# Moving the scan of the decays and four small operations inside the recurrence of a streaming encoder step

### What does this kernel compute?

```python
def step(S, inp):                      # one token; S is a 64 x 64 state for each head
    r_t, w_t, k_t, v_t, a_t, b_t = inp
    sa = jnp.einsum('bhij,bhj->bhi', S, a_t)
    S = S * w_t[:, :, None, :] + sa[..., None] * b_t[:, :, None, :] + v_t[..., None] * k_t[:, :, None, :]
    y = jnp.einsum('bhij,bhj->bhi', S, r_t)
    return S, y
...
w_log = -jax.nn.softplus(-(w0 + jnp.tanh(xw @ w1) @ w2)) - 0.5
decay = jnp.exp(-jnp.exp(w_log))       # w; exp(w_log) is exp(-0.5) * sigmoid(...)
kk = kk / jnp.maximum(jnp.sqrt(jnp.sum(kk * kk, axis=-1, keepdims=True)), 1e-12)
k = k * (1.0 + (a - 1.0) * k_a)        # the gate of k
y, S = wkv7_scan(r, decay, k, v, -kk, kk * a, S0)
```

### What was edited?

The scan becomes a function of its own; VectorE issues it ahead of the state update of slot 5 rather than behind it, and in the first pass ahead of the loop. Four times a round, the scaling of the state by its decay goes from VectorE to ScalarE. The gate of k (gate times k_a plus 1 - k_a) goes from GpSimd to ScalarE in slot 6, with GpSimd waiting for it. Two of the three pieces of `decays` that VectorE copied are written by ScalarE's exponentials, which read the sums themselves; the three exponentials stand ahead of the one that overwrites the sums, with a wait between. GpSimd spreads v over the streams in slot 9 rather than slot 6.

```diff
--- before.py
+++ after.py
@@ -1252,6 +1252,7 @@
         mixes_used(dve)
         dve_keys(dve, 0)
         dve_halve(dve, 0, chain)
+        dve_scan(dve, 0, chain)
         for k in range(7):
             dve_prepare(dve, 0, k, chain)
         dve_norms(dve, 0)
@@ -1761,7 +1762,15 @@
 
     def act_states(act, f, k):
         for step, n in STEPS[k]:
-            if step == "u":
+            if step == "pre":
+                if n == 0:
+                    act.wait_ge(S("state_zeroed"), f + 1)
+                    if f:
+                        emptied(act, ("state", f - 1, NPT - 1))
+                else:
+                    emptied(act, ("state", f, n - 1))
+                act.activation(state_d[:, :, :], state_p[:, :, :], ACT.Copy, scale=decays[:, f % 3, n:n + 1]).then_inc(S("state_scaled"), 1)
+            elif step == "u":
                 bank = filled(act, ("u", f, n))
                 if n:
                     filled(act, ("y", f, n - 1))
@@ -1785,14 +1794,22 @@
                 read(act.activation(k_t[:, f, TP:T], ps[:, bank, 0:P], ACT.Copy), ("s_out", f))
 
     def act_prepare(act, f, k, chain):
+        if k == 6:
+
+            act.wait_ge(S("kk_a_made"), f + 1)
+            act.activation(gate_a[:, :], gate_a[:, :], ACT.Identity, scale=col("k_a", f), bias=one_minus_ka[:, f:f + 1]) \
+               .then_inc(S("gate_k_made"), 1)
         if k == 8:
 
             act.wait_ge(S("sums_made"), f + 1)
             filled(act, ("ss", f))
             act.activation(e_neg[:, :], c_mid[:, :], ACT.Exp, scale=GAMMA)
+            act.activation(decays[:, f % 3, NPT - 1:NPT], c_mid[:, TP - 1:TP], ACT.Exp, scale=-GAMMA)
+            act.activation(decays[:, f % 3, NPT:], c_mid[:, TP + TS - 1:T:TS], ACT.Exp, scale=-GAMMA)
+            act.activation(decays[:, f % 3, 0:NPT - 1], decays[:, f % 3, 0:NPT - 1], ACT.Exp, scale=-GAMMA).then_inc(S("decays_read"), 1)
+            act.wait_ge(S("decays_read"), f + 1)
             act.activation(c_mid[:, :], c_mid[:, :], ACT.Exp, scale=-GAMMA)
-            act.activation(c_sum[:, :], c_sum[:, :], ACT.Exp, scale=-GAMMA)
-            act.activation(decays[:, f % 3, :], decays[:, f % 3, :], ACT.Exp, scale=-GAMMA).then_inc(S("decays_made"), 1)
+            act.activation(c_sum[:, :], c_sum[:, :], ACT.Exp, scale=-GAMMA).then_inc(S("decays_made"), 1)
 
     def pool_rec(pool, i, chain):
         for k in range(SLOTS):
@@ -1802,7 +1819,7 @@
                 if i - 1:
                     pool.wait_ge(S("state_p_stored"), 32 * (i - 1))
                 pool.memset(state_p[:, :, :], 0.0).then_inc(S("state_zeroed"), 1)
-            if tile_of(i - 1) and k == 6:
+            if tile_of(i - 1) and k == 9:
 
                 f = i - 1
                 if f:
@@ -1847,8 +1864,7 @@
             pool.wait_ge(S("kk_normed"), f + 1)
             pool.wait_ge(S("gate_a_made"), f + 1)
             pool.tensor_tensor(tmp_q[:, :], kk[:, :], gate_a[:, :], MUL).then_inc(S("kk_a_made"), 1)
-            pool.wait_ge(S("kk_a_made"), f + 1)
-            chain(pool.tensor_scalar(gate_a[:, :], gate_a[:, :], col("k_a", f), one_minus_ka[:, f:f + 1], MUL, ADD))
+            pool.wait_ge(S("gate_k_made"), f + 1)
             pool.tensor_tensor(k_t[:, f, :], k_t[:, f, :], gate_a[:, :], MUL).then_inc(S("k_made"), 1)
         elif k == 9:
 
@@ -1880,6 +1896,8 @@
                     dve_centre(dve, i - 2, chain)
                 elif k == 3:
                     dve_variance(dve, i - 2)
+            if tile_of(i + 1) and k == 5:
+                dve_scan(dve, i + 1, chain)
             if tile_of(i - 1):
                 dve_states(dve, i - 1, k, chain)
             if tile_of(i - 2) and k == 8:
@@ -1985,15 +2003,16 @@
                                    ps[:, bank, :].rearrange("p (k q t) -> p k q t", k=2, q=2),
                                    gram_masks("mask_p" if u < NPT else "mask_s"), MUL), key)
 
+    def dve_scan(dve, f, chain):
+
+        chain.wait()
+        if f:
+            dve.wait_ge(S("r_made"), 2 * f)
+        chain.mark(dve.tensor_tensor_scan(c_sum[:, :], tab("keep"), sig_w[:, :], 0.0, MUL, ADD))
+
     def dve_prepare(dve, f, k, chain):
 
-        if k == 5:
-
-            chain.wait()
-            if f:
-                dve.wait_ge(S("r_made"), 2 * f)
-            chain.mark(dve.tensor_tensor_scan(c_sum[:, :], tab("keep"), sig_w[:, :], 0.0, MUL, ADD))
-        elif k == 6:
+        if k == 6:
             chain.wait()
             mid = c_sum[:, HD - 1:TP:P]
             dve.tensor_tensor(c_mid[:, 0:TP].rearrange("p (n t) -> p n t", n=NPT), c_sum[:, 0:TP].rearrange("p (n t) -> p n t", n=NPT),
@@ -2003,9 +2022,7 @@
 
             d = decays[:, f % 3, :]
             chain.wait()
-            dve.tensor_tensor(d[:, 0:NPT - 1], c_mid[:, P - 1:TP - P:P], c_sum[:, P + HD - 1:TP:P], ADD)
-            dve.tensor_copy(d[:, NPT - 1:NPT], c_mid[:, TP - 1:TP])
-            chain(dve.tensor_copy(d[:, NPT:], c_mid[:, TP + TS - 1:T:TS]))
+            chain(dve.tensor_tensor(d[:, 0:NPT - 1], c_mid[:, P - 1:TP - P:P], c_sum[:, P + HD - 1:TP:P], ADD))
             dve.tensor_tensor(c_sum[:, :], c_mid[:, :], sig_w[:, :], SUB).then_inc(S("sums_made"), 1)
         elif k == 10:
 
@@ -2057,14 +2074,9 @@
                 if n:
                     filled(dve, ("u", f, n - 1))
                 read(dve.tensor_copy(u_pre[:, :, :], ps[:, bank, 0:P].rearrange("p (h i) -> p h i", h=2)), ("pre", f, n))
-                if n == 0:
-                    dve.wait_ge(S("state_zeroed"), f + 1)
-                else:
-                    emptied(dve, ("state", f, n - 1))
-                chain.mark(dve.tensor_scalar(state_d[:, :, :], state_p[:, :, :], decays[:, f % 3, n:n + 1], None, MUL))
             elif step == "out":
                 bank = filled(dve, ("state", f, n))
-                chain.wait()
+                dve.wait_ge(S("state_scaled"), NPT * f + n + 1)
                 filled(dve, ("y", f, n))
                 for hh in range(2):
                     rows = slice(hh * HD, (hh + 1) * HD)
```

### What did one profiled run look like?

How to read it: one execution, slowest core, us unless ns; L and a number is a source line. 1 busy time by engine, 2 the same in 40 slices (tenths; PEclk the granted TensorE clock), 3 DMA queues, 4 the chain that set the end, 5 groups by cost and what they waited for, 6 DMA issues and landing times.

```text
span 2030.0 us, 37267 instructions
## 1 busy us (share of the span) xinstructions
PE 1930.5 (95%) x15616; PEld 1831.6 (90%) x15616; DVE 1015.0 (50%) x1820; ACT 760.6 (37%) x1332; POOL 160.8 (8%) x167
## 2 busy tenths in 40 slices
PE   4999888999999999999999999999999999999996
PEld 4999767877778999999999999996689999999996
DVE  7844356777764666332233354176856533233334
ACT  5844255545534243221122233236844322112221
POOL 0000223223330000000000000002300000000000
PEclk9999989989989999999999999999999999999998
DMA  4111000000001212212211122326521221222121
GB/s 173 68 63 50 11 1 15 16 15 16 14 14 61 109 69 84 84 63 71 97 63 68 65 97 84 124 99 268 208 80 63 89 79 63 82 85 70 61 65 65
DMA packets 30470, 150.70 MB, mean 74 GB/s; under 512 B 4801, under 2 KB 7617, under 8 KB 18017
## 3 DMA queue, kind: packets, MB, share of 16 engines
q1 hardware_dynamic: 30304, 148.32, 21.1%
HBM read 137.84 MB, written 10.47 MB: 73 GB/s over the span
## 4 chain that ended last, share of the span: by engine, by line
PE 85%; DVE 8%; issue 4%; ACT 2%; DMA 1%; SPq 0%; DVEq 0%; POOL 0%; ACTq 0%; POOLq 0%
PE ps L682 20%; PE ps L684 20%; PE ps L683 20%; PE ps L1502 3%; PE ps L774 2%; PE ps L776 2%; PE ps L775 2%; PE ps L1487 1%; DVE gram L1984 1%; PE ps L1464 1%; PE ps L2181 1%; PE ps L1420 1%; PE ps L1426 1%; PE ps L1383 1%; PE ps L1533 1%
## 5 line engine op out<-in xcount | busy, mean ns | idle before, releaser
L682 PE MATMUL ps<-x_hi,w_hi 128*128 128x320 f32 x2192 | 680.7, 311 | 15.4 <-DVE x_lo L832 14.4
L684 PE MATMUL ps<-x_hi,w_lo 128*128 128x320 f32 x2192 | 678.1, 309 | 0.0
L683 PE MATMUL ps<-x_lo,w_hi 128*128 128x320 f32 x2064 | 638.6, 309 | 0.0
L677 DVE TENSOR_TENSOR w_lo<-raw,w_hi 128x2048 fp32r<-128x2048 f32 (+3 forms) x109 | 227.4, 2086 | 486.0 <-ACT w_hi L670 485.9
L682 PEld LDWEIGHTS ps<-x_hi,w_hi 128*128 128x128 f32 x2192 | 413.4, 189 | 18.2 <-issue 16.2
L684 PEld LDWEIGHTS ps<-x_hi,w_lo 128*128 128x128 f32 x2192 | 413.4, 189 | 0.0
L683 PEld LDWEIGHTS ps<-x_lo,w_hi 128*128 128x128 f32 x2064 | 389.4, 189 | 0.2
L670 ACT ACTIVATE w_hi<-raw 128x2048 fp32r<-128x2048 f32 (+3 forms) x109 | 190.2, 1745 | 490.9 <-PE ps L684 490.9
L682 PE MATMUL ps<-hid_hi,w_hi 128*128 128x320 f32 x704 | 217.5, 309 | 0.0
L684 PE MATMUL ps<-hid_hi,w_lo 128*128 128x320 f32 x704 | 217.5, 309 | 0.0
L683 PE MATMUL ps<-hid_lo,w_hi 128*128 128x320 f32 x704 | 217.5, 309 | 0.0
(11 more groups left out here) (265 smaller groups left out, 2788.4 us busy)
## 6 DMA issues: line engine op xcount, KB each, us to landing
raw<-in_w_gate SPq DMA_DIRECT2D x22, 1024.0 KB, 4.8
raw<-in_w_up SPq DMA_DIRECT2D x22, 1024.0 KB, 4.8
raw<-in_w_down SPq DMA_DIRECT2D x16, 768.0 KB, 4.3
raw<-in_w_down SPq DMA_DIRECT2D x16, 640.0 KB, 3.9
raw<-in_w_kv SPq DMA_DIRECT2D x8, 1024.0 KB, 4.7
past_k<-in_past_k SPq DMA_DIRECT2D x8, 1024.0 KB, 7.4
past_v<-in_past_v SPq DMA_DIRECT2D x8, 1024.0 KB, 5.2
raw<-in_w_r SPq DMA_DIRECT2D x4, 1024.0 KB, 6.9
```

What stands on the lines that cost most here:

```text
L677: dve.tensor_tensor(w_lo[:, slot, 0:n], raw[:, slot, 0:n], w_hi[:, slot, 0:n].bitcast(F32), SUB) \
L682: pe.matmul(out, w, x, start=start, stop=False)
L683: pe.matmul(out, w, xl, start=False, stop=False)
L684: return pe.matmul(out, wl, x, start=False, stop=stop)
```

### How long did it take before?

| | before |
|---|---|
| median of 3 runs | 2038.03 us (2036.87 to 2040.02) |
| profiled execution, its time | 2031.74 us |
| span in the profile | 2030.0 us |
| PE busy | 1930.5 us, 95% |
| VectorE (DVE) busy | 1015.0 us, 50% |
| ScalarE (ACT) busy | 760.6 us, 37% |
| GpSimd (POOL) busy | 160.8 us, 8% |
| mean granted TensorE clock | 0.984 of full speed |
| scans (L1995) | 8, of 1477 to 2129 ns |
| scalings of the state (L2064) | 32, of 275 to 1230 ns |

### What was expected?

The prediction took VectorE to set TensorE's pace in slots 5 to 8 of a round. From 2038 us it took 11 us for waits and 4 us for clock: 2023 us, range 2012 to 2034.

### Faster or slower?

The edit saved 0.69% of the run time.

| | before | after |
|---|---|---|
| median | 2038.03 us (2029.96 to 2040.02, 5 runs) | 2019.85 us (2014.56 to 2021.76, 5 runs) |
| ratio of the times | | 0.9931, 95% interval 0.9909 to 0.9954 |
| profiled execution, its time and span | 2031.74, 2030.0 us | 2014.56, 2012.8 us |
| mean granted TensorE clock there | 0.984 | 0.991 |

The change made the kernel faster by 0.5 to 0.9%. The medians lie 18.2 us apart; the ratio stands for 14 us. The difference between the two lies within the spread of the kernel before: its five runs reach from 2029.96 to 2040.02 us, and a later series of 18 runs had its median at 2033.15 us. The profiled execution after is the fastest of its five; the other four have a mean granted clock of 0.986 or 0.987.

A forecast was written before the change was run, and what follows sets the result against it.

The forecast's parts named there:

- The scan put into idle time: VectorE, slots 5 to 8: the scan of 2.13 us goes into 2.86 us of idle time before the first state update.
- Nearly all of TensorE's waits gone, 11 us: TensorE's waits for the masking and the second state update, 1.8 us a round, nearly all go: 6 x 1.8 = 11 us.
- Only the gate could hold the chain on ScalarE, by some tenths: ScalarE's queue: the gate, waiting for GpSimd ahead of the copy of u, could hold the chain some tenths of a microsecond.
- The clock gives back 4 us: TensorE's granted clock, which fell after waits in some rounds: with fewer gaps, 4 us should come back.
- The way to a slower kernel: TensorE's clock falls in three more rounds, up to 5.6 us each: 2044 us; slower by over 0.2% had chance 0.07.

### Why was the prediction right?

The prediction said 2023 us, from 2012 to 2034, with an 82% chance of a gain; 2019.85 us was measured. The main cause of the gain is the place of the scan: moved alone, it took the kernel before from 2033.15 us, its median over 18 executions, to 2018.47 us, a ratio of 0.9929, as much as the whole change (0.9931). With the whole change but the scan put back, the kernel took 2029.62 us. The place of the scan works in two ways, a shorter chain in each round of the recurrence and a higher mean clock of TensorE. An undisturbed round, in what follows, is one whose granted clock is full throughout: with the scan moved alone it took 49.0 us instead of 50.16, and the mean clock was 0.986 to 0.988 instead of 0.977 to 0.985.

**The scan put into idle time: right.** The prediction said that in the middle of a round VectorE sets the pace: it idles 2.86 us ahead of the first state update, and the scan of 2.13 us behind that update holds up the masking of the merge's product, for which TensorE waits. The wait went: 0.7 us in an undisturbed round before, none after. The stretch from the first state update of a round to the second, in which VectorE was busy almost without a gap, fell from 9.50 to 8.15 us. The scan also became shorter, 1.48 us, since in its new place no operation of GpSimd runs beside it; that was not foreseen.

**Nearly all of TensorE's waits gone, 11 us: the term that was mis-sized.** The prediction took both waits, 1.8 us in each of six rounds, as gone. An undisturbed round fell from 50.16 to 49.11 us, so six rounds give 6.3 us. The second wait, for the second state update, fell only from 1.5 to 0.9 us. The sum had counted each instruction of VectorE at the length it had before, less what was moved. But the lengths change with what GpSimd does at that moment: the copy of the sums went from 0.74 to 1.56 us and the difference of sums from 0.83 to 1.63 us, each beside an operation of GpSimd that now stood in another place. The later spread of v over the streams, a GpSimd operation, is one cause: with it put back to its old place, an undisturbed round took 48.52 us, 0.6 us less than with the whole change (one run).

**Only the gate could hold the chain on ScalarE, by some tenths: the size right, the operation wrong.** The gate of k did not hold the copy of u, which stands behind it: the copy still waited 1.42 us for TensorE. The scaling of the state did hold the chain. It took 0.39 us on ScalarE (0.28 us on VectorE when nothing stood against it), ahead of a table load that began 344.33 - 338.60 = 5.73 us after the clearing of the state, against 350.20 - 344.76 = 5.44 us before. From the clearing to the first state update it is 354.62 - 344.76 = 9.86 us before and 348.75 - 338.60 = 10.15 us after, 0.3 us more. With the scan alone moved, and so the scaling still on VectorE, it stayed at 9.83 to 9.86 us in the undisturbed rounds. These gains and losses add up: 0.3 us more up to the first state update, 9.50 - 8.15 = 1.35 us less from there to the second, and the same behind it; that makes -1.05 us, and 50.16 - 49.11 = 1.05 us was measured. That is why the scan alone has a round of 49.0 us, no worse than that of the whole change.

**The clock gives back 4 us: right in direction, too small.** The prediction gave no working for these 4 us. A straight line through clock and span of 18 executions of the kernel before falls by 1.5 us for each 0.001 of mean granted clock; the execution with the lowest clock, 0.977, has a span of 2036.0 us, the fastest of those with the highest, 0.985, one of 2024.5 us. The median clock went from 0.9815 before to 0.987 in the five executions of the changed kernel, which by this rate is some 8 us. The median spans, 2031.35 and 2018.0 us, differ by 13.4 us; some 5 us are left for the chain, near the 6.3 us of the rounds. This split is an estimate. That the clock follows the waits was tested on the kernel before: spare matmuls in TensorE's queue, two of them in the wait for the second state update, left the round at 50.19 us and the work of VectorE as it was, raised the median clock to 0.989, and took the time from 2033.15 to 2023.00 us.

**The way to a slower kernel: wrong.** The prediction's strongest rival was that the clock falls in three more rounds. It fell in fewer: of the seven stretches between two clearings of the state, four were below 0.95 in the profiled execution before and two in the one after, and the mean clock was 0.986 or more in all five executions after, 0.985 or less in all 18 before.

The two errors have opposite signs, some 5 us too much for the chain and some 4 us too little for the clock, so it is partly luck that the sum came out near. What is left open is which wait makes the clock fall in a given execution: some rounds of the kernel before had the same waits and kept the full clock.

### What carries over to other kernels?

Look for an instruction that is ready early and stands in its engine's queue behind one that waits: here moving it into that idle time was worth as much as the whole change. Price a wait of TensorE in the middle of dense work by more than its length, since the clock can fall behind it: here, filling about 1.1 us of waiting in a round was worth some 9 us of the whole. Compare the time with the mean granted clock over many executions, and read the chain from rounds with full clock. When VectorE's or GpSimd's work is moved, look again at what runs beside what: an operation's length from the old trace holds only for the old neighbours.

### What did the runs show of the hardware?

**The clock can fall behind a short wait.** Three stretches of the kernel before (length, busy time of PE, PEld, DVE, ACT, POOL, then PEclk); TensorE had waited 0.67 us for the masking until 358.00 us:
```profile
356.00:359.00 3.00, 2.33 (x30) 2.22 (x30) 2.97 (x7) 0.69 (x1) 2.90 (x3) 1.00 0.01 3
359.00:362.00 3.00, 3.00 (x20) 2.93 (x19) 3.00 (x9) 1.26 (x4) 2.92 (x3) 0.59 0.00 0
362.00:365.00 3.00, 3.00 (x17) 2.67 (x16) 2.92 (x5) 0.36 (x2) 1.30 (x1) 0.50 0.02 5
```
From 362 to 365 us the granted clock is 0.50, the level of 1.2 GHz, while TensorE is busy all the time. The same five matmuls took 0.74 us at the full clock and 1.27 us there:
```profile
354.38 0.74 PE L1464 MATMUL ps<-table,inv_f 128*128 128x128 f32 x5
...
363.76 1.27 PE L1464 MATMUL ps<-table,inv_f 128*128 128x128 f32 x5
```
The round that began at 452.74 us had the same wait of 0.7 us and kept 1.00. What a fall costs depends on who sets the pace: in the stretch shown it was VectorE, and the second state update still came 9.49 us after the first, against 9.50 us in an undisturbed round; the loss came behind it. The Trainium skill, in "TensorE: Matmul & The Clock Gate", section "What's actually happening", says that the clock has these two levels and is set by how busy TensorE has lately been; the trace agrees: the stretch at 0.50 is the lower level, and with the spare matmuls put into TensorE's queue the mean clock rose from 0.9815 to 0.989 in the median. Executions of one program, the kernel before, differed, from 0.977 to 0.985.

**Some instructions of VectorE and GpSimd hold each other up, for whole instructions.** With the whole change, the copy of 128x128 numbers took 1.56 us when it started at 352.31 us beside GpSimd's product of 352.00 to 353.78 us: it ended at 353.87 us, just behind it. It took 0.22 us with GpSimd idle, in the run with the spread of v put back. The scan took 1.48 us with nothing of GpSimd beside it, 2.13 us before, and 2.76 us with the scan alone put back, where GpSimd had begun a product just ahead of it. GpSimd's product of kk and the gate took 2.72 us before, where it began under the scan, and 1.54 us after. Not every instruction is held: the masking, which reads a PSUM tile, took its usual 0.56 us at 349.80 us, beside GpSimd's product of 349.22 to 350.76 us. The Trainium skill, "SBUF — State Buffer", section "SBUF: two separate sides", says that the two engines share a pair of ports, and that the instruction that has taken it keeps it until it ends while one of the other engine that needs it waits; these ends agree with that.
